# Two-layer hybrid decoder step on eight cores: the order of sample work, gates and gate exponentials, and cached value products moved from VectorE to GpSimd and TensorE

## What was changed

- `ML_P`: the three exponentials of `p_mi` on ACT become a step `p_me` of their own, behind `mq 1` and `mv 0`; `mv 0` moves ahead of `mk 0`.
- `ms 1` moves from between the last two steps of the mLSTM to the second to last period, between `x_tr` and `x_av` of the last block.
- The four `s5_gate` steps are put in front of the cross-attention's list, and the first 14 of its steps are woven with the first 14 of `XS`. The list now begins `s5_gate 0, xs, s5_gate 1, ms 2, s5_gate 2, xk 0, s5_gate 3, xk 1, xa_q 0, ms 3, xa_g 0, xk 2`, and ends `xm 5, xa_q 3, xv 0, xa_av 2 0, xv 1, xa_g 3, xv 2, xa_sc 3 0, xv 3, xv 4, xa_av 2 1, xv 5, xa_sc 3 1, xv 6, xa_av 3 0, xv 7, xa_av 3 1, xe`.
- `s5_out` runs for blocks 0 and 1 ahead of the output stage, and then for block b + 2 behind `out` of block b.
- `v_product` moves to GpSimd, and the sums of a product are four float32 matmuls with `sel16` (128 partitions to 16 rows, 256 columns each) that accumulate over all 8 pieces in bank 5. ACT copies that bank once; `xe` turns the result with the identity. DVE has no `xv` step left. The sample's small steps rotate over bank 4 alone.
- A product of values in buffer c % 2 waits for the matmuls of piece c - 2.

```diff
-ML_P = [("mf",), ("mq", 0), ("mi",), ("mq", 1), ("mk", 0), ("mk", 1), ("mv", 0), ("mv", 1), ("mo", 0), ("mo", 1), ("gate", 0), ("gate", 1)]
+ML_P = [("mf",), ("mq", 0), ("mi",), ("mq", 1), ("mv", 0), ("me",), ("mk", 0), ("mk", 1), ("mv", 1), ("mo", 0), ("mo", 1), ("gate", 0), ("gate", 1)]
...
         units[-2][1:1] = of([("ms", 0)])
+        units[-2][6:6] = of([("ms", 1)])
         yield from weave(sum(units[NBLK:2 * NBLK], []), of(S5))
         yield from units[-1][0]
-        yield "ms", l, 1
         yield from units[-1][1]
-        for b in range(NBLK):
-            yield "s5_gate", l, b
...
-        yield from weave(xa, of(XS))
-        for fo in range(2):
-            yield "s5_out", l, 0, fo
+        xa = [("s5_gate", l, b) for b in range(NBLK)] + xa
+        yield from weave(xa[:14], of(XS[:14]))
+        yield from weave(xa[14:], of(XS[14:]))
+        for b in range(2):
+            for fo in range(2):
+                yield "s5_out", l, b, fo
         yield "s5_sample", l
         for b in range(NBLK):
             for hf in range(2):
                 yield "out", l, b, hf
-                if b + 1 < NBLK:
-                    yield "s5_out", l, b + 1, hf
+                if b + 2 < NBLK:
+                    yield "s5_out", l, b + 2, hf
...
# tensor_program
         def xs(l, i):
-            R.rotate([4, 5])
+            R.rotate([4])
+            e.wait_ge(*Wt.ready("G", l))
...
+        def xv(l, c):
+            if c == 0:
+                take(("xvs", l), "A", 5)
+            ps = banks[5]
+            e.wait_ge(*S.xvp.at(l, c))
+            for k in range(4):
+                ins = e.matmul(ps[0:NS, 0:256], lhsT=kc("sel16"), rhs=kvp[c % 2][:, 256 * k:256 * k + 256], start=(c == 0 and k == 0), stop=(c == 7 and k == 3))
+            ins.then_inc(*(R.event(("xvm", l, c)) if c < 7 else R.filled(("xvs", l))))
+
         def xe(l):
-            R.rotate([4, 5])
+            R.rotate([4])
             ps = take(("xav", l), "V")
-            e.wait_ge(*S.xacc.at(l))
+            e.wait_ge(*R.empty(("xvs", l)))
...
# scalar_program
-        def p_mi(l, g, b):
+        def p_me(l, g, b):
             e.wait_ge(*S.mlg.at(l, b))
...
         def xs(l, i):
+            e.wait_ge(*mixed(l, 1))
...
+        def xv(l, c):
+            if c == 7:
+                evac(("xvs", l), xs_acc[0:NS, :], bk(("xvs", l))[0:NS, 0:256])
...
# vector_program
-        def xv(l, c):
-            v_product(l, c)
-            e.wait_ge(*S.xvp.at(l, c))
-            dst = xs_acc if c == 0 else xs_part
-            e.wait_ge(*V.now())
-            ins = e.tensor_reduce(out=dst, in_=kvp[c % 2].rearrange("p (k x) -> p x k", k=4), axis=AX.X, op=ALU.add)
-            ins.then_inc(*S.xkr.up(l, 8 + c))
-            if c > 0:
-                e.wait_ge(*S.xkr.at(l, 8 + c))
-                tt(xs_acc, xs_acc, xs_part, ALU.add).then_inc(*(V.up() if c < 7 else S.xacc.up(l)))
...
# gpsimd_program
+        def v_product(l, c):
+            weights = AP(xs_s.tensor, xs_s.offset + 16 * c, [list(xs_s.ap[0]), [1, 16], [0, 64]])
+            e.wait_ge(*S.ld_kv[c % 2].at(l, 4 + c // 2))
+            if c < 2:
+                e.wait_ge(*S.xkr.at(l, 6 + c))
+                e.wait_ge(*R.empty(("xt", l, 5)))
+            else:
+                e.wait_ge(*R.full(("xvm", l, c - 2)))
+            e.tensor_tensor(out=kvp[c % 2].rearrange("p (a d) -> p a d", d=64), in0=kv[c % 2].rearrange("p (a d) -> p a d", d=64), in1=weights,
+                            op=ALU.mult).then_inc(*S.xvp.up(l, c))
...
                 if c < 8:
                     k_product(l, c)
+                else:
+                    v_product(l, c - 8)
```

More of the change, by code:

```diff
@@ L543, in build @@
         xkp = sig("pool_xkp", DEPTH, 8)
-        xvp = sig("dve_xvp", DEPTH, 8)
-        xkr = sig("dve_xk", DEPTH, 16)
+        xvp = sig("pool_xvp", DEPTH, 8)
+        xkr = sig("dve_xk", DEPTH, 8)
         xm = sig("dve_xm", DEPTH, 3)
@@ L549, in build @@
         xpn = sig("dve_pn", DEPTH)
-        xacc = sig("dve_xacc", DEPTH)
         smix = sig("dve_smix", DEPTH)
@@ L1004, in xm @@
                 e.transpose(ps[:, 0:4], mxe, kc("ident", 0, 4)[:, 0:4]).then_inc(*R.filled(key))
+        def xv(l, c):
[6 more added lines that the diff above has]
+            ins.then_inc(*(R.event(("xvm", l, c)) if c < 7 else R.filled(("xvs", l))))
         def xe(l):
-            R.rotate([4, 5])
+            R.rotate([4])
             ps = take(("xav", l), "V")
-            e.wait_ge(*S.xacc.at(l))
+            e.wait_ge(*R.empty(("xvs", l)))
             for i in range(2):
-                ins = e.matmul(ps[:, i * NS:(i + 1) * NS], lhsT=xs_acc[:, i * 128:(i + 1) * 128], rhs=kc("sel16"), start=True, stop=True)
+                ins = e.matmul(ps[:, i * NS:(i + 1) * NS], lhsT=xs_acc[0:NS, i * 128:(i + 1) * 128], rhs=kc("ident", 0, NS)[:, 0:NS], start=True, stop=True)
             ins.then_inc(*R.filled(("xav", l)))
@@ L1164, in tensor_program @@
                      p_mk=p_mk, p_mv=p_mv, p_mo=p_mo, x_sc=x_sc, x_tr=x_tr, x_av=x_av, x_st=x_st, x_inter=x_inter, x_mean=x_mean, x_var=x_var,
-                     rs=rs, ms=ms, xa_q=xa_q, xa_g=xa_g, xa_sc=xa_sc, xa_av=xa_av, xs=xs, xm=xm, xe=xe, s5_in=s5_in, s5_in_s=s5_in_s, s5k=s5k, s5v=s5v, s5y=s5y,
+                     rs=rs, ms=ms, xa_q=xa_q, xa_g=xa_g, xa_sc=xa_sc, xa_av=xa_av, xs=xs, xm=xm, xv=xv, xe=xe, s5_in=s5_in, s5_in_s=s5_in_s, s5k=s5k, s5v=s5v, s5y=s5y,
                      s5_samp=s5_samp, s5_gate=s5_gate, s5_out=s5_out, s5_sample=s5_sample, out=out, out_s=out_s)
@@ L1468, in s5_sample @@
                 evac(key, sst[:, fo, :], bk(key)[:, 0:NS], AF.Sigmoid)
-        steps = dict(norm_a=norm_a, norm_b=norm_b, norm_s=norm_s, memkv=memkv, p_rv=p_rv, p_gate=p_gate, p_mf=p_mf, p_mi=p_mi, p_mq=p_mq, p_mv=p_mv,
+        steps = dict(norm_a=norm_a, norm_b=norm_b, norm_s=norm_s, memkv=memkv, p_rv=p_rv, p_gate=p_gate, p_mf=p_mf, p_me=p_me, p_mq=p_mq, p_mv=p_mv,
                      p_mo=p_mo, x_tr=x_tr, x_inter=x_inter, x_sqr=x_sqr, x_xo=x_xo, x_mean=x_mean, x_var=x_var, rs=rs, ms=ms,
-                     xa_q=xa_q, xa_g=xa_g, xa_sc=xa_sc, xa_av=xa_av, xs=xs, xm=xm, s5_in=s5_in, s5_in_s=s5_in_s, s5d=s5d, s5t=s5t, s5k=s5k, s5y=s5y, s5_samp=s5_samp, s5_gate=s5_gate, s5_out=s5_out,
+                     xa_q=xa_q, xa_g=xa_g, xa_sc=xa_sc, xa_av=xa_av, xs=xs, xm=xm, xv=xv, s5_in=s5_in, s5_in_s=s5_in_s, s5d=s5d, s5t=s5t, s5k=s5k, s5y=s5y, s5_samp=s5_samp, s5_gate=s5_gate, s5_out=s5_out,
                      s5_sample=s5_sample)
@@ L1837, in xa_av @@
             tt(mix[:, 6 + i, ts(b)], recd, xa_qg(b)[1][:, i, :], ALU.mult).then_inc(*S.mix.up(l, 2, b, i))
-        def v_product(l, c):
-            weights = AP(xs_s.tensor, xs_s.offset + 16 * c, [list(xs_s.ap[0]), [1, 16], [0, 64]])
-            e.wait_ge(*S.ld_kv[c % 2].at(l, 4 + c // 2))
-            e.wait_ge(*S.xkr.at(l, 6 + c))
-            if c == 0:
-                e.wait_ge(*R.empty(("xt", l, 5)))
-            e.tensor_tensor(out=kvp[c % 2].rearrange("p (a d) -> p a d", d=64), in0=kv[c % 2].rearrange("p (a d) -> p a d", d=64), in1=weights,
-                            op=ALU.mult).then_inc(*S.xvp.up(l, c))
         def xk(l, c):
@@ L2119, in vector_program @@
         steps = dict(norm_b=norm_b, norm_s=norm_s, memkv=memkv, prep=prep, p_qk=p_qk, p_mi=p_mi, p_mk=p_mk, x_sc=x_sc, x_st=x_st, x_sqr=x_sqr, x_xo=x_xo,
-                     x_mean=x_mean, x_fin=x_fin, rs=rs, ms=ms, xa_av=xa_av, xk=xk, xm=xm, xv=xv, xe=xe,
+                     x_mean=x_mean, x_fin=x_fin, rs=rs, ms=ms, xa_av=xa_av, xk=xk, xm=xm, xe=xe,
                      s5c=s5c, s5k=s5k, s5v=s5v, s5x=s5x, s5_samp=s5_samp, s5_out=s5_out, s5_sample=s5_sample, out=out, out_s=out_s)
```

## The program it belongs to

```
ret_out = _head_norm(ro, ret_gn) * silu(r_g)                      # A retention, chunks of 128
lf = log_sigmoid(m_f + ml_b_f);  ig = m_i + ml_b_i                # B mLSTM, running maximum as stabiliser
mh = mh * sigmoid(m_o);  ml_out = _head_norm(mh, ml_gn) * silu(m_g)
sy = gelu(sy);  sy = sy * sigmoid(sy @ s5_w_glu)                  # C S5 state space model
s5_out = sy * silu(s_g)
s = einsum('bthd,bmhd->bhtm', q, mk) * d ** -0.5                  # D cross-attention into 256 memory tokens
xa_out = einsum('bhtm,bmhd->bthd', softmax(s), mv) * silu(a_g)
```

## The kernel as it stood

| | us |
|---|---|
| median of 3 runs (1275.99 to 1283.58) | 1277.52 |
| the profiled execution, its own time | 1266.32 |
| its span on core 0, the slowest of 8 (1244.8 to 1264.8) | 1264.8 |
| busy in that span: TensorE | 878.1 (69%) |
| DVE | 752.1 (59%) |
| ACT | 491.0 (39%) |
| GpSimd | 159.8 (13%) |

### Its profile

The page is one execution under the profiler, slowest core; times in us unless marked ns, Lnnn a source line. Parts: engine busy times, 40 slices in busy tenths (PEclk is TensorE's granted clock), DMA queues, the critical chain, the costliest instruction groups (busy, mean ns, idle before and its releaser), DMA issues.

```text
span 1264.8 us, 19096 instructions; the slowest of 8 cores (1244.8 to 1264.8 us)
## 1 busy us (share of the span) xinstructions
PE 878.1 (69%) x6700; PEld 429.8 (34%) x6700; DVE 752.1 (59%) x1395; ACT 491.0 (39%) x730; POOL 159.8 (13%) x178
## 2 busy tenths in 40 slices
PE   0358975877777885549596966776878696727782
PEld 0124533443433532214243533343334432203331
DVE  0254569757877347665644577657787518585554
ACT  0341342434445563512541241343445364522432
POOL 2000000044200044000010000015210016110000
PEclk9878978988999697859897887889898697767787
DMA  9923163200012675371492263200010595341313
GB/s 180 251 74 115 51 134 34 37 8 1 2 18 35 130 117 173 133 166 67 147 250 89 66 150 34 34 4 7 1 18 2 113 107 124 111 166 67 132 68 135
DMA packets 85692, 112.23 MB, mean 89 GB/s; under 512 B 10016, under 2 KB 55264, under 8 KB 84576
## 3 DMA queue, kind: packets, MB, share of 16 engines
q1 hardware_dynamic: 55344, 72.77, 19.4%
q0 software_dynamic: 30256, 38.24, 18.4%
HBM read 105.55 MB, written 26.91 MB: 105 GB/s over the span
## 4 chain that ended last, share of the span: by engine, by line
PE 40%; DVE 24%; issue 12%; ACT 9%; DMA 9%; POOL 3%; SPq 2%; DVEq 1%; ACTq 0%; POOLq 0%
PE ps L675 15%; PE ps L1026 8%; DMA s_mix<-ck 6%; DVE s_F L1484 4%; PE ps L681 4%; DVE s_wch L1484 3%; POOL s_F L2156 2%; PE ps L700 2%; DVE s_hnT L1492 2%; PE ps L890 2%; DVE s_F L1885 2%; SPq L2233 2%; DMA s_bifs<-bifs 2%; PE ps L693 1%; ACT L1183 1%
## 5 line engine op out<-in xcount | busy, mean ns | idle before, releaser
L675 PE MATMUL ps<-s_hnT,s_wch 128*128 128x512 bf16 x1536 | 396.8, 415 | 38.4 <-ACT s_qb L1183 22.7
L675 PEld LDWEIGHTS ps<-s_hnT,s_wch 128*128 128x128 bf16 x1536 | 153.9, 105 | 246.1 <-issue 110.2
L1183 ACT ACT_TABLE_LOAD x80 | 102.6, 1283 | 146.0 <-PE ps L675 71.3
L1026 PE MATMUL ps<-s_mix,s_wch 128*128 128x512 bf16 x512 | 128.3, 415 | 16.1 <-DVE s_mix L1484 11.9
L1183 ACT ACTIVATE s_F<-ps 128x512 f32<-128x512 f32 (+2 forms) x100 | 62.4, 675 | 110.2 <-PE ps L980 56.4
L681 PE MATMUL ps<-s_wch,s_hnT 128*128 128x260 bf16 (+1 forms) x512 | 72.9, 299 | 27.3 <-DVE s_wch L1484 15.1
L1026 PEld LDWEIGHTS ps<-s_mix,s_wch 128*128 128x128 bf16 x512 | 53.2, 105 | 87.4 <-issue 37.6
L1484 DVE TENSOR_TENSOR s_F<-ps,s_F 128x512 f32<-128x512 f32 x80 | 51.2, 685 | 52.3 <-PE ps L675 34.4
L681 PEld LDWEIGHTS ps<-s_wch,s_hnT 128*128 128x128 bf16 x512 | 52.1, 106 | 41.8 <-issue 29.4
L2132 POOL DMA_DIRECT2D s_wch<-w_in x14 | 12.6, 900 | 386.5 <-PE ps L796 228.0
L1484 DVE TENSOR_TENSOR s_ET<-ps,s_kf 128x512 bf16<-128x512 f32 x64 | 41.1, 684 | 29.8 <-PE ps L796 28.2
(11 more groups left out here) (309 smaller groups left out, 1435.4 us busy)
## 6 DMA issues: line engine op xcount, KB each, us to landing
s_wch<-w_in POOLq DMA_DIRECT2D x12, 1024.0 KB, 12.2
s_F<-c_rope SPq DMA_DIRECT2D x8, 1024.0 KB, 5.8
s_mix<-ck POOLq DMA_DIRECT2D x16, 512.0 KB, 6.0
s_mix<-cv POOLq DMA_DIRECT2D x16, 512.0 KB, 6.3
s_hnT<-xT SPq DMA_DIRECT2D x2, 2048.0 KB, 13.2
s_xb<-xT SPq DMA_DIRECT2D x2, 2048.0 KB, 20.0
s_F<-xT SPq DMA_DIRECT2D x2, 2048.0 KB, 23.8
s_mix<-xT SPq DMA_DIRECT2D x2, 2048.0 KB, 25.4
```

The lines of the kernel that those rows point to most:

```text
L675: ins = e.matmul(ps[:, :], lhsT=wb[:, kt, c0:c0 + 128], rhs=hnT[:, kt, ts(b)], start=(kt == 0), stop=(kt == 7))
L1026: ins = e.matmul(ps[:, :], lhsT=wo[:, kt, cc(dt_ % 4)], rhs=mix[:, kt, ts(b)], start=(kt == 0), stop=(kt == 7))
L1183: e.activation(out=out, in_=in_, func=func, **kw).then_inc(*R.emptied(key))
```

## Timing with the edit

Faster: a run takes 4.3% less time than it did.

The changed kernel runs in 0.9565 of the time before, 95% interval 0.948 to 0.965. It ran four times: 1220.92, 1225.91, 1268.45 and 1287.11 us. Run again later, it gave 1220.98 us (1215.26 to 1224.71), ratio 0.9546, 0.9489 to 0.9602. Against the median shown before, 1277.5, the first ratio is 55.6 us off. The two profiled executions differ by less: 1266.32 and 1225.91, 40.4 us, where the prediction had 42.2. The profiled execution of the kernel before is faster than each of its 48 others on record (1269.65 us and more), so a stage that is compared with it shows less gain than the medians do.

What follows compares the result with a forecast made beforehand. No engine was full (TensorE 69%, DVE 59%), so chains bound the kernel. Gains of 8.0 + 18.8 + 15.4 = 42.2 us off 1266.3 gave 1224.1, or 1235 measured like the median; range 1225 to 1248, wider 1214 to 1264.

Steps and rivals of the forecast that it cites:

- the rival of faster keys: Cross-attention's key stretch runs at its transfers' pace, 8 us a layer shorter than the predicted 62: 1219 us, chance 0.15.
- Later exponentials: mLSTM periods: reordering the gate exponentials cuts TensorE's wait for the second half of the queries; 4.0 us a layer, 8.0 in all.
- TensorE must wait with `mv 1` for a bank that DVE empties after the S5 steps: In the mLSTM period where DVE idles 4.56 us, this new wait leaves a gain of 3.3 us.
- Chain until the value products: Sample chain, through the key products: first value product 13.9 us earlier in layer 0, 17.1 in layer 1; key stretch unchanged at 62.
- First value product to `xe`: End of cross-attention, value products on GpSimd and sums on TensorE: 42.6 us instead of 36.5, a loss of 6.1 a layer.
- the loop was limited by nearly the same before: moving it frees DVE, not the loop: Value product loop of cross-attention: eight products on GpSimd take 33.1 us, paced by loads, so the move does not shorten it.
- `s5_out` two ahead: Output stage: start 3.5 us a layer later, waits for `mix` and others cut by 10.8 and 11.6; 15.4 us gained in all.
- The rule on GpSimd and DVE: Value products and `xa_av` gate products exclude each other for a whole instruction; if all 16 were held, 11 us more.

## Review

### Why the prediction held, and where its steps were off

The direction, the order of size and the mechanisms of the chain, of the exponentials and of `s5_out` held. Two terms were mis-sized, and the value products had the wrong sign in company. By ratio the kernel gained 4.4%, where 42.2 of 1266.3 is 3.3%. Put at 0.9565 of 1277.5 us, the changed kernel takes 1222: 13 under the forecast's 1235 and under its own range of 1225 to 1248, within the wider one of 1214 to 1264. Nearest in number is the rival of faster keys (1219), but by luck: the key stretch, which it has 8 us shorter, kept its 62.

- **Later exponentials**: 8.0 forecast, 5.8 alone. The step "TensorE must wait with `mv 1` for a bank that DVE empties after the S5 steps" is the one that kept the estimate small, and it is what happened, with 17.0 us of such waits. What I spread over the layers (4.0 each) does not show in the marks of this part alone (about 1 us). In the changed kernel layer 1's part is 5.0 us shorter up to its last transpose, layer 0's not at all; what makes the 5.0 is open.
- **Chain until the value products**: forecast 13.9 and 17.1 earlier; measured 16.1 (15.5 and 0.6) and 13.9 (13.5 and 0.4). 31.0 forecast, 30.0 found. The key stretch kept its 62 us, by other terms than before: its third piece late, three gate blocks in it, and some 22 us between last key and first value product instead of 25. The last mLSTM output came 3.5 us earlier against my 2.
- **First value product to `xe`**: 6.1 of loss forecast; 2.8 / 1.7 measured in the first profile of the changed kernel and 4.5 / 5.1 in the second (41.5 / 42.3 us), 3.5 in the mean. Two executions of one kernel differ here by nearly as much as the term. Sizes: the product is 1.89 us and not 2.34; the sums 1.9 a piece lie in my 1.7 to 3.4, but the last piece's were put at 3.4; and the last `xa_av`, put at 3.7 "as before", took 1.9 (549.32 to 551.21), behind the last sums and not behind 9 us of idle TensorE. These last two are 3.3 us of what was too much. The statement "the loop was limited by nearly the same before: moving it frees DVE, not the loop" failed in the company of the chain: DVE's queue would have been the limit (46.1 / 44.9), and the whole is 15 us slower without the move.
- **`s5_out` two ahead**: 15.4 forecast, 18.9 alone. The start cost exactly the 3.5 a layer. In the stage 12.9 / 12.4 us went, forecast 10.8 / 11.6: the difference is in small steps, as two of the stage's six pairs of `s5_out` matmuls (0.59 us a pair) moved ahead of it too.
- **The rule on GpSimd and DVE**: the gate product of `xa_av`, alone 0.69 us, took 2.12 and 2.36 on core 5, in the two places where it began within a value product (below). There DVE waited, not GpSimd, whose value products were all 1.89 to 1.91 on that core. On cores 2 and 6 the DVE product began first in three places, and the value product took 2.35 to 2.44. On core 5 it costs 1.4 to 1.7 us once a layer and not sixteen times, and the 11 us that I gave as its worst did not come. What the Trainium skill (SBUF — State Buffer, "Who interferes with whom") says of it, that whichever comes second waits for the whole instruction, agrees with these rows.

```profile
521.34 1.89 POOL L2162 TENSOR_TENSOR s_F<-s_mix,s_F 128x1024 f32<-128x1024 f32 x1 [0.33 <-PE ps L1013]
```

```profile
521.66 2.12 DVE L1499 TENSOR_TENSOR s_mix<-s_F,s_qb 128x512 bf16<-128x512 f32 x1
```

### What to carry to other kernels

Where a step waits for two things, moving either alone gives little and both give the whole: list everything that is ready late before pricing an edit, and test the parts together as well as apart (9 faster and 5.5 slower made 18.8 faster). Work moved off an engine is worth what stands behind it in that engine's queue in the new order, not in the old one. Work moved onto a TensorE that stands idle can cost less than its own length, as the steps beside it may then run at a higher granted clock (16.7 us of sums, 4.7 us less for attention). A price that is found by doubling a cost holds upwards only: 18.6 us for 1.7 us a piece more, 3 for 1.4 less.

### What the runs showed of the hardware

- GpSimd's two products of the same size, float32 128 x 1024 from two operands in SBUF, take 2.34 us for keys (query repeated every 256 columns) and 1.89 for values (each weight repeated over 64). Written as bf16 the value product still takes 1.90. (Undisturbed: beside a DVE product a key product took up to 4.49 and a value product up to 2.44.)
- A float32 matmul of 128 partitions to 16 rows and 256 columns leaves two records, and eight records take 1.90 us in a row, 0.48 a matmul; the first piece after 6 us without TensorE work took 3.57. Granted clock in the cross-attention window was 0.84, and 0.78 before.
- TensorE's granted clock from the first value product to the end of `xe` (layer 0 / layer 1, median of the cores) was 0.64 / 0.65 before, 0.91 / 0.92 with the float32 sums on it, and 0.80 / 0.80 with bf16 sums. Four matmuls of 512 columns take 1.86 us at the lower of its two levels (1.2 GHz) and 1.02 at the higher (2.4 GHz).
- 512 KB of keys took 6.0 us in the median before and 8.0 now, and 15.2 in one case on the chain that ended last, at a time when S5 and sample transfers run that they used to follow (start, us, what):

```profile
447.92 2.37 POOL s_F L2151
450.83 15.20 DMA s_mix<-ck
466.24 2.34 POOL s_F L2151
```
